# Retention output in two steps, scheduled apart, on alternating PSUM banks

### What is the reference?

```python
kv = einsum("bnchd,hc,bnche->bnhde", kc, k_decay, vc)
state = chunk_decay * state + kv                  # from chunk to chunk
intra = einsum("bnhcm,bnmhe->bnche", scores * intra_decay, vc)
inter = einsum("bnchd,hc,bnhde->bnche", qc, q_decay, states)
ret = intra + inter
ret = ret * rsqrt(mean(ret * ret, axis=-1) + EPS) # per head
yB = silu(gr) * ret
m = sigmoid(sa) * (yA @ W_A) + sigmoid(sb) * (yB @ W_B)
```

### What was edited?

`ret_B` is split: `ret_B1` holds the output matmuls and the state update, `ret_B2` the normalization, the gate and the transposes. The output goes to bank 6 for even chunks and to bank 2 for odd ones. Both callers issue the steps in a new order, in which `B2` of a chunk comes after `B1` of the next. In `retention()` there are now twelve steps, each followed by `cast_quantum()`, where there were eight.

```diff
@@ -632,18 +632,16 @@
 
     def tok_phase(st_idx, cb):
         blks = tok_blocks(("q", "v", "k", "gr"))
+        sched = {1: [("A", 0)], 2: [("A", 1), ("B1", 0)], 3: [("A", 2), ("B1", 1), ("B2", 0)]}
         for t in range(4):
             for (nm, w_, k_, sl) in blks:
                 tok_unit(nm, t, w_, k_, True, cb, st_idx, bpair=(0, 1))
-            if t >= 1:
-                ret_A(t - 1, (t - 1) % 2)
-            if t >= 2:
-                ret_B(t - 2, (t - 2) % 2)
+            for kind, tt_ in sched.get(t, []):
+                ret_step(kind, tt_)
         for (nm, w_, k_, sl) in blks:
             wfree(sl)
-        ret_A(3, 1)
-        ret_B(2, 0)
-        ret_B(3, 1)
+        for kind, tt_ in (("A", 3), ("B1", 2), ("B2", 1), ("B1", 3), ("B2", 2), ("B2", 3)):
+            ret_step(kind, tt_)
 
     stv = [0]
 
@@ -688,34 +686,48 @@
             tt("dve", sc[:, par].rearrange("p j n -> p (j n)"), banks[4 + par],
                dtab[:, par].rearrange("p j n -> p (j n)"), ALU.mult, [bk(4 + par), "dtab"], [("scT", sci)])
 
-    def ret_B(t, sci):
+    def ret_B1(t, sci):
         cur = stv[0] % 2
-        pT = pT_all
+        ob = (6, 2)[t % 2]
         sc = scT[sci]
         for j in range(4):
-            mm1(banks[6][:, j * 128:(j + 1) * 128], bk(6), qTd[sci][:, j, :], stbf[cur][:, j, :],
+            mm1(banks[ob][:, j * 128:(j + 1) * 128], bk(ob), qTd[sci][:, j, :], stbf[cur][:, j, :],
                 [("qTd", sci), ("stbf", cur)], start=True, stop=False)
             for par in range(2):
                 h = 2 * j + par
-                mm1(banks[6][:, h * 64:(h + 1) * 64], bk(6), sc[:, par, j, :], v_t[t][:, h * 64:(h + 1) * 64],
+                mm1(banks[ob][:, h * 64:(h + 1) * 64], bk(ob), sc[:, par, j, :], v_t[t][:, h * 64:(h + 1) * 64],
                     [("scT", sci), ("v_t", t)], start=False, stop=(par == 1))
         kv_update(t)
-        act(sqr, banks[6], AF.Square, [bk(6)], ["sqr"])
+
+    def ret_B2(t):
+        ob = (6, 2)[t % 2]
+        pT = pT_all
+        act(sqr, banks[ob], AF.Square, [bk(ob)], ["sqr"])
         S.add("dve", lambda e: e.tensor_reduce(out=ssq, in_=sqr.rearrange("p (h d) -> p h d", h=8),
                                                op=ALU.add, axis=AX.X), ["sqr"], ["ssq"])
         act(ssq, ssq, AF.Ln, ["ssq", "epsc"], ["ssq"], bias=epsc[:, 0:1], scale=1.0 / 64.0)
         act(ssq, ssq, AF.Exp, ["ssq"], ["ssq"], scale=-0.5)
-        tt("dve", tmp2.rearrange("p (h d) -> p h d", h=8), banks[6].rearrange("p (h d) -> p h d", h=8),
-           ssq.unsqueeze(2).broadcast_to([128, 8, 64]), ALU.mult, [bk(6), "ssq"], ["tmp2"])
+        tt("dve", tmp2.rearrange("p (h d) -> p h d", h=8), banks[ob].rearrange("p (h d) -> p h d", h=8),
+           ssq.unsqueeze(2).broadcast_to([128, 8, 64]), ALU.mult, [bk(ob), "ssq"], ["tmp2"])
         tt("pool", ybt, tmp2, sgr[t], ALU.mult, ["tmp2", ("sgr", t)], ["ybt"])
         for j in range(4):
             transp(pT[:, j, :], bk(3), ybt[:, j * 128:(j + 1) * 128], ["ybt"])
         copy("act", ybT[:, :, t * 128:(t + 1) * 128], pT[:, 0:4, :], [bk(3)], ["ybT"])
 
+    RET_ORDER = (("A", 0), ("A", 1), ("B1", 0), ("A", 2), ("B1", 1), ("B2", 0), ("A", 3), ("B1", 2), ("B2", 1),
+                 ("B1", 3), ("B2", 2), ("B2", 3))
+
+    def ret_step(kind, t):
+        if kind == "A":
+            ret_A(t, t % 2)
+        elif kind == "B1":
+            ret_B1(t, t % 2)
+        else:
+            ret_B2(t)
+
     def retention():
-        for f, t, b in ((ret_A, 0, 0), (ret_A, 1, 1), (ret_B, 0, 0), (ret_A, 2, 0), (ret_B, 1, 1), (ret_A, 3, 1),
-                        (ret_B, 2, 0), (ret_B, 3, 1)):
-            f(t, b)
+        for kind, t in RET_ORDER:
+            ret_step(kind, t)
             cast_quantum()
 
     def merge(xb):
```

### What does the profiler show before the change?

The page is one execution under the profiler, slowest core; times in us unless marked ns, Lnnn a source line. Parts: engine busy times, 40 slices in busy tenths (PEclk is TensorE's granted clock), DMA queues, the critical chain, the costliest instruction groups (busy, mean ns, idle before and its releaser), DMA issues.

```text
span 1609.7 us, 16570 instructions; the slowest of 8 cores (1594.3 to 1609.7 us)
## 1 busy us (share of the span) xinstructions
PE 1140.0 (71%) x5056; PEld 489.9 (30%) x5056; DVE 496.7 (31%) x762; ACT 563.5 (35%) x829; POOL 417.7 (26%) x453
## 2 busy tenths in 40 slices
PE   1257647654557999763879997638799976488995
PEld 0112212222223334332333442323344423233442
DVE  0255546544212113433130224332302344222002
ACT  1074574672212234523223244231242442212310
POOL 0043333244211430232105312321053123111600
PEclk9977678786678899986889998859899988598998
DMA  9557767689999445533233455212344642024571
GB/s 144 155 182 105 153 174 107 109 160 188 105 161 188 138 113 112 149 106 104 79 131 126 111 105 182 95 71 79 131 131 105 126 162 83 23 79 157 145 138 58
DMA packets 191574, 199.91 MB, mean 124 GB/s; under 512 B 137088, under 2 KB 161792, under 8 KB 178688
## 3 DMA queue, kind: packets, MB, share of 16 engines
q1 hardware_dynamic: 160048, 158.97, 34.1%
q0 software_dynamic: 27280, 31.49, 16.7%
q10 hardware_dynamic: 4160, 8.39, 1.4%
HBM read 221.94 MB, written 39.85 MB: 163 GB/s over the span
## 4 chain that ended last, share of the span: by engine, by line
PE 59%; DVE 11%; ACT 9%; DMA 8%; issue 7%; POOL 5%; DVEq 0%; POOLq 0%; ACTq 0%; SPq 0%
PE ps L369 55%; DMA sb_wring<-scr 4%; DVE sb_hidT L342 3%; PE ps L485 2%; ACT sb_L L338 2%; ACT L338 2%; DVE sb_xc L355 2%; POOL sb_hidT L342 2%; DMA sb_sin_s<-sin 2%; POOL sb_ybt L342 1%; PE ps L372 1%; DVE sb_xT L355 1%; ACT sb_hidT L338 1%; PE ps L376 1%; ACT sb_sqb L338 1%
## 5 line engine op out<-in xcount | busy, mean ns | idle before, releaser
L369 PE MATMUL ps<-sb_hT,sb_wring 128*128 128x512 bf16 x1920 | 476.6, 403 | 99.8 <-DMA sb_wring<-scr 65.2
L369 PEld LDWEIGHTS ps<-sb_hT,sb_wring 128*128 128x128 bf16 x1920 | 194.0, 102 | 367.9 <-issue 169.2
L369 PE MATMUL ps<-sb_wring,sb_hT 128*128 128x512 bf16 x768 | 211.8, 439 | 53.7 <-DVE sb_hidT L342 51.0
L369 PE MATMUL ps<-sb_hidT,sb_wring 128*128 128x512 bf16 x1024 | 232.8, 387 | 10.2 <-POOL sb_hidT L342 10.2
L342 POOL TENSOR_TENSOR sb_hidT<-sb_rl 128x512 bf16<-128x512 f32 x128 | 134.1, 1048 | 227.4 <-ACT sb_rl L338 227.4
L338 ACT ACT_TABLE_LOAD x106 | 136.0, 1283 | 109.5 <-PE ps L369 44.9
L369 PEld LDWEIGHTS ps<-sb_hidT,sb_wring 128*128 128x128 bf16 x1024 | 101.6, 99 | 137.0 <-issue 20.9
L369 PEld LDWEIGHTS ps<-sb_wring,sb_hT 128*128 128x128 bf16 x768 | 82.1, 110 | 180.2 <-issue 121.3
L355 DVE SCALAR_TENSOR_TENSOR sb_hT<-sb_xT,sb_g,sb_rstd 128x512 bf16<-128x512 f32 x96 | 69.4, 794 | 217.4 <-PE ps L369 180.3
L338 ACT ACTIVATE sb_rl<-ps 128x512 f32<-128x512 f32 x128 | 76.5, 597 | 170.1 <-PE ps L369 162.3
L485 PE MATMUL ps<-sb_sqb,sb_ones 128*128 128x512 bf16 x128 | 56.7, 466 | 103.2 <-ACT sb_sqb L338 101.3
(11 more groups left out here) (91 smaller groups left out, 947.8 us busy)
## 6 DMA issues: line engine op xcount, KB each, us to landing
sb_wring<-scr SPq DMA_DIRECT2D x100, 1024.0 KB, 7.0
sb_wring<-scrw SPq DMA_DIRECT2D x32, 1024.0 KB, 6.7
sb_xT<-xT SPq DMA_DIRECT2D x8, 2048.0 KB, 13.7
scr<-w_in POOLq DMA_DIRECT2D x10, 1024.0 KB, 24.3
scr<-w POOLq DMA_DIRECT2D x8, 1024.0 KB, 43.9
scrw<-w POOLq DMA_DIRECT2D x8, 1024.0 KB, 80.9
outT<-sb_xT ACTq DMA_DIRECT2D x4, 2048.0 KB, 7.2
scr<-w_out POOLq DMA_DIRECT2D x2, 1024.0 KB, 18.6
```

The costliest lines, as they stand in the source:

```text
L369: e.matmul(o, lhsT=l, rhs=r, start=st, stop=sp), rk, [okey])
```

### How long did it take before?

| what | value |
|---|---|
| time, median of 2 runs | 1609.54 us (1609.01 to 1610.06) |
| the profiled execution's own time | 1611.27 us |
| span of its slowest core (core 4) | 1609.7 us |
| spans of the other cores | 1594.3 to 1608.6 us |
| TensorE busy with matmuls | 1140.0 us (71%) |
| ScalarE busy | 563.5 us (35%) |
| VectorE busy | 496.7 us (31%) |
| GpSimd busy | 417.7 us (26%) |
| share of TensorE in the chain that ended last | 59% |

### What happened to the run time?

Run time went down by 1.0%.

The changed kernel took 1594.33 us (median of 7 runs) against 1609.98 us for the kernel before (6 runs). In two of the seven, of 1741.08 and 1745.61 us, one die had a lower clock; the other five have a median of 1593.62 us, 16.4 us less than before. The ratio without the two is 0.9897, with a 95% interval of 0.9883 to 0.991, so the gain is 14.5 to 18.8 us of 1610.

The account below looks back on a forecast made before the run. TensorE's program order was taken to bound the retention part of the last three main stages. Three times 6.4 us (19 us) plus half of some 3 us gave about 21 us: 1589 us, range 1580 to 1598 us.

Parts of the forecast that it names:

- the wait that goes: Last three main stages, t=2: TensorE's gap between the state update's matmuls and the next projections disappears, 9.4 us a stage.
- 1.65 us: Projections behind the t=2 gap: without a pause they take 7.39 us instead of 9.04 us, 1.65 us less a stage.
- a table load between two Silus: ScalarE, before the Silu of t=3: no Ln or Exp stands between, so a load of 1.28 us goes.
- the chain that is added at the end: End of each retention part in the last three main stages: chunk 3's chain stands alone, adding about 5.9 us.
- The sum of 6.4 us a stage: Each of the last three main stages: 9.4 + 1.65 + 1.28 - 5.9 = 6.4 us, three times 19 us.
- the chain itself is not shortened: Retention of the last three main stages: old-length waits remain in t=3 and at the two chains behind it.
- an exchange of 3 us: First main stage: the same exchange without the projections, some 3 us, half counted because its merge waits for weights.
- The strongest way to slower: First main stage: four earlier casts delay the merge's weights, say 30 us, ending at about 1620 us; no separate chance.
- The term that was off: Whole kernel: the gains of the three stages and half the first stage's exchange add up to about 21 us.

Follow-up runs that it names:

- the mixed stages alone: New order only in the last three main stages, first main stage with its old order and eight casts; ratio to the kernel before 0.984 (0.9751 to 0.9929).

### Why was the prediction right, and which term was off?

**The main cause.** The time fell because, in each of the last three stages, TensorE no longer stops behind the state update of chunk 0: the projections of the next chunk come first. That shortened the retention parts of these three stages from 190.8 to 172.4 us in the mean over the cores. With the new order in these three stages alone they took 172.0 us, and the mean span of the cores fell by 18.9 us. It is the order and not the second bank: with the two banks and the old order these parts stayed at 190.8 us, and the time at 0.9975 (0.9923 to 1.0027) of before.

**The terms of a stage.** The prediction took 9.4 us for the wait that goes; in the changed kernel the projections start with no wait. It took 1.65 us because these projections would no longer follow a pause: they took 7.62 us instead of 9.04 us, which is 1.4 us. The rest is a short wait of 0.40 us for VectorE between their two halves. The two levels of the granted clock account for the gain: after the pause of 9 us it was 0.50 of full speed (1.2 GHz) for the first 3.2 us and these matmuls came 0.43 us apart, without the pause it was 1.00 (2.4 GHz) throughout and they came 0.22 us apart. It took 1.28 us for a table load between two Silus: it is gone, and transposes to scores went from 3.25 to 1.98 us. In the Trainium skill, the page ScalarE: Activation LUTs (section "What ACT_TABLE_LOAD costs") gives about 1283 ns for every load, and the trace agrees with a mean of 1283 ns. The further drain of about 1380 ns that the section counts with every switch does not show here: the time from transposes to scores became shorter by 1.27 us, the load alone. And it took 5.9 us for the chain that is added at the end: 5.95 us. The sum of 6.4 us a stage was measured as 6.1 us.

**The waits that stay.** The prediction said that the chain itself is not shortened. TensorE's four waits for the transposes in the second main stage were 9.02, 9.08, 6.86 and 6.93 us before. Three of them are there with their old lengths, 9.17, 6.85 and 6.93 us, and the fourth is the added chain's of 5.37 us, since the square of a chunk stands in ScalarE's queue behind the next chunk's state cast, and TensorE has no other work in front of the transposes. That is why a reordering of the whole output stage moves the time by one per cent.

**The first main stage.** Of an exchange of 3 us the prediction counted half. The retention part got 1.3 us shorter, and 0.8 us of it were gone by the next stage; with the new order in this stage alone the cores' mean span was 1602.0 us, that of before. So this term was too large by 1.0 to 1.5 us. The strongest way to slower, that the casts issued earlier delay the merge's weights by some 30 us, did not happen. They were three and not four, because eleven casts were left at this point and eight of them stood in the retention before.

**The term that was off.** The sum treated everything behind the retention parts as moving up with them: 21 us were forecast, 16.4 us came (14.5 to 18.8 us by the interval). That is the step that failed in size. In the mean over the cores of the profiled executions the gain was 15.3 us: 18.3 us in the three retention parts and 0.5 us in the first main stage, less 2.3 us in the merges of the three stages, 0.9 us in the rest of these stages and 0.3 us ahead of the change. The merges grew where TensorE waits for the weights of the second half: 7.0 us on one core of each pair (0 and 1, 2 and 3, and so on), 5.1 to 5.9 us on the other, where before most cases had 5.1 us. With these weights not loaded, in both kernels, the change was worth 23.0 us, and the merges became shorter by 1.3 us. That a part of the loss lies in this wait is shown by those two runs; over half of the difference that they make lies in other stretches, for a reason that is not shown. Nor does the new order of the three stages always bring the longer wait: with the order of the first main stage put back, the merges took 160.8 us (163.9 us in the whole change, 161.6 us before), and the mean span of the profiled execution was 3.6 us lower. What makes the wait longer in one case and not in the other stays open. That the neighbour's loads lengthen it is only argued, from one core in each pair being hit, and from the rate of the transfer. Core 0 moved 419 to 446 GB/s through the burst in the kernel before (1085 to 1110 us, 40 slices):

```profile
GB/s 0 0 0 0 0 0 0 0 0 0 0 0 0 131 131 328 419 433 446 433 433 419 433 419 419 446 144 13 13 0 0 0 0 0 0 13 0 0 0 0
```

and fell to 342, 356 and 114 GB/s within it in the changed kernel (1082 to 1105 us):

```profile
GB/s 0 0 0 0 0 0 0 0 0 0 0 0 0 85 157 399 442 342 356 114 328 399 427 399 370 427 442 427 328 43 29 14 0 0 0 0 0 0 0 0
```

In the Trainium skill, HBM Reference (section "Specifications (TRN2)") says that two cores share the bandwidth of one memory domain, and that a core streaming alone reaches about 425 GB/s and with its neighbour streaming about 358 GB/s. The burst of 419 to 446 GB/s agrees with the first figure; of the dip, 342 and 356 GB/s lie near the second, and 114 GB/s lies far below it. No run here let one core of a pair run alone. How the two cores of a pair stand to each other in time is not in the traces, so how often such bursts meet in other executions stays open.

### What carries over to other kernels?

When a stage is split and pipelined, count the waits in the order in which each engine gets its instructions: this one had four before and four after, three of them with the old length, and 3.5 of the 6.1 us a stage were the difference between the one that went (9.4 us) and the shorter one that came (5.95 us). The rest was a table load and projections that no longer started at half the clock. A wait that is moved off TensorE can come back through another engine's queue: with only the transposes moved back, TensorE waited 5.16 us for VectorE and 5.96 us for ScalarE in the same stage. And a stage that is made shorter need not carry everything behind it along: with nearly the same gain in the retention parts, the cores' mean span fell by 15.3 us in the whole change and by 18.9 us with the mixed stages alone, and 2.1 us of the difference were waits for loads that start only when a buffer comes free (18.7 us in sum and 16.6 us).

### What did the runs show of the hardware?

A 1 MB weight block was waited for 6.8 to 7.4 us on one core of every pair and 5.1 to 5.9 us on the other, in the same execution of the changed kernel and in all three mixed stages. With the mixed stages alone reordered, the same wait was 6.2 to 7.3 us on one core of every pair in the first of the three stages, and 5.1 to 5.2 us on all eight cores in the last. The same 32 matmuls took 9.04 us after a pause of 9 us in TensorE's work, 7.39 us without a pause, and 7.62 us with one of 0.40 us in their middle.
